# Expert gathers in two stages: permuting the expert numbers apart from the gates, with two moves in the order of the work around it

**Profiler page.** How to read it: one execution, slowest core, us unless ns; L and a number is a source line. 1 busy time by engine, 2 the same in 40 slices (tenths; PEclk the granted TensorE clock), 3 DMA queues, 4 the chain that set the end, 5 groups by cost and what they waited for, 6 DMA issues and landing times. The chain is left out here.

```text
span 3516.5 us, 41806 instructions
## 1 busy us (share of the span) xinstructions
PE 2744.6 (78%) x15534; PEld 1227.2 (35%) x15534; DVE 2085.0 (59%) x4857; ACT 831.7 (24%) x1948; POOL 968.1 (28%) x868
## 2 busy tenths in 40 slices
PE   7999899998757566565689999999986566556564
PEld 4555655564211111111155556555642121011110
DVE  4975641167596676555469566311776957765554
ACT  1126740032322111111111266300322221111111
POOL 0000410013445444444300004000244454444442
PEclk9999999999766655656589999999997675665656
DMA  5231542349999999999942325323599999999997
GB/s 221 100 112 69 196 178 107 134 166 421 420 383 421 421 420 418 421 421 419 397 176 99 113 72 218 144 96 133 221 420 421 403 417 421 421 420 421 420 419 304
DMA packets 134532, 1020.24 MB, mean 290 GB/s; under 512 B 15268, under 2 KB 16996, under 8 KB 24756
## 3 DMA queue, kind: packets, MB, share of 16 engines
q0 software_dynamic: 110592, 805.36, 55.3%
q1 hardware_dynamic: 19864, 199.42, 14.8%
q10 hardware_dynamic: 3872, 12.78, 1.1%
HBM read 1013.40 MB, written 4.10 MB: 289 GB/s over the span
## 5 line engine op out<-in xcount | busy, mean ns | idle before, releaser
L2441 DVE CUSTOM_DVE_ANT_0 arena<-arena 128x1024 f32<-128x1024 f32 x768 | 927.6, 1225 | 557.8 <-DMA arena<-in_experts_dram,arena 554.7
L2014 POOL DMA_INDIRECT arena<-in_experts_dram,arena x768 | 860.1, 1120 | 1225.7 <-PE bank L2249 892.0
L2249 PE MATMUL bank<-arena 128*32 128x512 f32 x3072 | 651.8, 996 | 672.6 <-DVE arena L2453 672.6
L2058 ACT COPY arena<-bank 128x512 f32<-128x512 f32 x544 | 297.5, 593 | 959.7 <-PE bank L2163 915.0
L2249 PEld LDWEIGHTS bank<-arena 128*32 128x32 f32 x3072 | 110.5, 152 | 1113.3 <-DVE arena L2453 856.8
L2163 PE MATMUL bank<-hn,consts 32*32 32x512 f32 x2240 | 339.1, 765 | 0.0
L906 DVE SCALAR_TENSOR_TENSOR arena<-arena,vec 128x399 f32<-128x399 f32 (+1 forms) x576 | 315.4, 626 | 0.0
L1010 PE MATMUL bank<-hT,arena 128*128 128x384 f32 x896 | 293.5, 491 | 10.0 <-PEq L669 10.0
L1691 PE MATMUL bank<-hT,arena 128*128 128x384 f32 x768 | 256.4, 488 | 0.0
L1010 PEld LDWEIGHTS bank<-hT,arena 128*128 128x128 f32 x896 | 171.8, 192 | 129.6 <-issue 13.4
L1854 DVE TENSOR_TENSOR arena<-bank,arena 128x384 f32<-128x384 f32 x32 | 17.8, 558 | 299.9 <-PE bank L1691 299.9
(11 more groups left out here) (276 smaller groups left out, 2842.6 us busy)
## 6 DMA issues: line engine op xcount, KB each, us to landing
arena<-in_w_big_dram SPq DMA_DIRECT2D x84, 2048.0 KB, 8.9
arena<-sums_scratch ACTq DMA_DIRECT2D x24, 512.0 KB, 5.1
arena<-in_experts_dram,arena POOLq DMA_INDIRECT x768, 15.0
arena<-mod_scratch SPq DMA_DIRECT2D x6, 1024.0 KB, 13.2
arena<-in_w_uq_dram SPq DMA_DIRECT2D x6, 768.0 KB, 5.1
arena<-in_w_ukv_dram SPq DMA_DIRECT2D x2, 1024.0 KB, 4.8
arena<-in_h0T_dram SPq DMA_DIRECT2D x2, 1024.0 KB, 6.4
out_new_state_dram<-arena SPq DMA_DIRECT2D x8, 256.0 KB, 3.2
```

Source lines behind the costliest of these rows:

```text
L2014: nc.gpsimd.indirect_dma_start(row(k), None, io["experts"], bass.IndirectOffsetOnAxis(ap=ei[:, t % 2, column(t, n):column(t, n) + 1], axis ...
L2058: K.took(nc.scalar.copy(spread_h[:, SPREAD_PLACES[place], c * 512:(c + 1) * 512], K.bank(name)[:, :]), name)
L2249: mm = nc.tensor.matmul(K.ps[ACC[c]][32 * a:32 * a + 32, :], Z[:, j % 2, a, 28 - 4 * r:60 - 4 * r], rw[:, D + c * 512:D + (c + 1) * 512], ...
L2441: nc.vector.tensor_tensor_reduce(out=U_rows, in0=U_rows, in1=spread_h[:, SPREAD_PLACES[spread_places()[n_use][0]], :], scale=1.0, scalar=0 ...
```

**Starting point.**

| | us |
|---|---|
| median of 3 runs | 3516.64 |
| lowest, highest | 3515.43, 3525.26 |
| the profiled execution's own time | 3518.27 |
| its span | 3516.5 |

**Reference program.**

```python
def peer(h, w_q, keys, u, v):
    def block(hb):                                   # 128 tokens
        q = (hb @ w_q).reshape(PEER_BLOCK, PEER_HEADS, 2, PEER_DQ // 2)
        s = jnp.einsum('thid,ikd->thik', q, keys).astype(jnp.float32)
        s1, i1 = lax.top_k(s[:, :, 0], PEER_TOPK)
        s2, i2 = lax.top_k(s[:, :, 1], PEER_TOPK)
        cand = (s1[..., :, None] + s2[..., None, :]).reshape(PEER_BLOCK, PEER_HEADS, PEER_TOPK * PEER_TOPK)
        sc, ci = lax.top_k(cand, PEER_TOPK)
        e = (jnp.take_along_axis(i1, ci // PEER_TOPK, axis=-1) * N_KEYS
             + jnp.take_along_axis(i2, ci % PEER_TOPK, axis=-1))
        g = jax.nn.softmax(sc, axis=-1)
        act = jax.nn.gelu(jnp.einsum('thkd,td->thk', u[e], hb).astype(jnp.float32), approximate=False) * g
        return jnp.einsum('thk,thkd->td', act.astype(hb.dtype), v[e])
...
    h2 = rmsnorm(x, g_norm2) * (1 + sc2) + sh2
    x = x + gt2 * peer(h2.reshape(b * L, D_MODEL), w_peer_q, peer_keys, peer_u, peer_v).reshape(b, L, D_MODEL)
```

**Modification.**

- The permutation is split. `permute` does 16 or 8 small matmuls per operand as before, but the expert numbers go to a PSUM bank of their own (`ids`) and wait only for the numbers (`ids_in`), and the gates go to another (`perm`) and wait for the gates (`perm_in`).
- VectorE reads the numbers out of PSUM in one copy in place of eight, and GpSimd and ScalarE wait for that copy (`ids` taken) in place of the semaphore `routed`.
- On TensorE the first permutation stands ahead of the third query chunk; before, it stood between its two halves.
- On ScalarE the statistics of the two latent tiles (`deviation(1)`, `deviation(2)`) stand ahead of the copies of the third query chunk and its scores; before, behind them.
- The first batch of the loop has no group of latent queries; the eleventh has two in place of one.

```diff
--- before.py
+++ after.py
@@ -288,6 +288,7 @@
         if step == "PS":
             G.add(("ps", 0, i), "act")
         if step == "PERM":
+            G.add(("ids", 0, 0), "dve")
             G.add(("perm", 0, 0), "dve")
         if step == "SPREAD":
             for c in range(2):
@@ -304,6 +305,7 @@
             G.add(("pq", i), "act")
             use(queries_chunk(i), ("pq", i))
         if step == "PERM":
+            G.add(("ids", t, i), "dve")
             G.add(("perm", t, i), "dve")
         if step == "SPREAD":
             for c in range(2):
@@ -386,7 +388,7 @@
 
 PARTS = [(0, 0), (0, 1), (1, None), (2, None)]
 PART_PIECES = 10
-QUERIES = (1, 1, 2, 1, 2, 1, 2, 1, 2, 1, 1, 1)
+QUERIES = (0, 1, 2, 1, 2, 1, 2, 1, 2, 1, 2, 1)
 QUERY_ORDER = [8, 9, 10, 11, 12, 13, 14, 15, 0, 1, 2, 3, 4, 5, 6, 7]
 FIRST_TODO = len(QUERIES)
 
...
@@ -1995,7 +1997,7 @@
             for t in range(T):
                 for n in range(SLOTS):
                     if n == 0 or (t, n) == (0, SLOTS // 2):
-                        pool.wait_ge(S["routed"], 1 + PARTS.index((t, (1 if n else 0) if t == 0 else None)))
+                        K.wait_taken(pool, ("ids", t, (1 if n else 0) if t == 0 else None))
                     own = t * SLOTS + n
                     k = ROW_OF[own]
                     old = use_before(own)
@@ -2068,12 +2070,12 @@
             for i in range(3):
                 take_out(i)
             soft(0, 0)
-            take_queries(2)
-            take_scores(0, 2)
             act.wait_ge(S["x_added"], 4)
             deviation(1)
             act.wait_ge(S["x_added"], 6)
             deviation(2)
+            take_queries(2)
+            take_scores(0, 2)
             take_queries(3)
             take_scores(0, 3)
             norm2_act_take(K, act, (1, 2))
@@ -2093,7 +2095,7 @@
                             name = ("g2", c, h)
                             K.took(nc.scalar.copy(g2[:, c, h * 512:(h + 1) * 512], K.bank(name)[:, :]), name)
                 if step == "SCORES":
-                    act.wait_ge(S["routed"], 1 + t)
+                    K.wait_taken(act, ("ids", t - 1, 1 if t == 1 else None))
                     act.wait_ge(S["v_done"], last_batch(ROW_S) + 1)
                     if t > 1:
                         act.wait_ge(S["x_out"], t - 1)
@@ -2136,18 +2138,18 @@
                                           start=k == 0, stop=k == KD - 1)
                 K.full(mm)
 
-            def permute(t, i, ready=True):
-                name = ("perm", t, i)
-                if ready:
+            def permute(t, i):
+                n = 1 + PARTS.index((t, i))
+                for v, src in enumerate((e1, ex.rearrange("p a b -> p (a b)"))):
+                    name = ("perm" if v else "ids", t, i)
                     K.wait_bank(pe, name)
-                pe.wait_ge(S["perm_in"], 1 + PARTS.index((t, i)))
-                for v, src in enumerate((e1, ex.rearrange("p a b -> p (a b)"))):
+                    pe.wait_ge(S["perm_in"] if v else S["ids_in"], n)
                     for g in range(4):
                         sel = K.ident.rearrange("p (n g) -> p g n", g=4)[:, g, :]
                         for q in range(4) if i is None else (2 * i, 2 * i + 1):
-                            mm = nc.tensor.matmul(K.bank(name)[32 * g:32 * g + 32, v * P + 32 * q:v * P + 32 * q + 32],
+                            mm = nc.tensor.matmul(K.bank(name)[32 * g:32 * g + 32, 32 * q:32 * q + 32],
                                                   src[:, 32 * q:32 * q + 32], sel, start=True, stop=True)
-                K.full(mm)
+                    K.full(mm)
 
             def spread_out(t, us):
 
@@ -2188,12 +2190,10 @@
             spread_out(0, (0, 1, 2, 3))
             for h, t in OUT_LATER:
                 out(h, t)
+            permute(0, 0)
             K.wait_weights(pe, ("big", W_PQ + 2))
-            K.wait_bank(pe, ("perm", 0, 0))
             K.wait_bank(pe, ("pq0", 2))
-            queries(2, (0, 1))
-            permute(0, 0, False)
-            queries(2, (2, 3))
+            queries(2, (0, 1, 2, 3))
             K.wait_taken(pe, ("pq0", 2))
             scores(0, 2)
             K.wait_weights(pe, ("big", W_PQ + 3))
@@ -2358,8 +2358,12 @@
                     k = steps(nc.vector.scalar_tensor_tensor(out=e1[:, a:e], in0=e1[:, a:e], scalar=float(NKEYS), in1=e2[:, a:e],
                                                              op0=ALU.mult, op1=ALU.add))
                     dve.wait_ge(S["dve_step"], k)
-                    k = steps(nc.vector.tensor_scalar(e1[:, a:e], e1[:, a:e], K.row[:, R_BASE:R_BASE + 1], None, ALU.add))
-                    dve.wait_ge(S["dve_step"], k)
+                    ins = nc.vector.tensor_scalar(e1[:, a:e], e1[:, a:e], K.row[:, R_BASE:R_BASE + 1], None, ALU.add)
+                    if part == parts[-1]:
+                        ins.then_inc(S["ids_in"], 1)
+                        dve.wait_ge(S["ids_in"], 1 + PARTS.index((t, part if t == 0 else None)))
+                    else:
+                        dve.wait_ge(S["dve_step"], steps(ins))
                     yield
 
             def gates(t, part):
@@ -2376,18 +2380,15 @@
             def permuted(t, part):
 
 
-                name = ("perm", t, part)
-                b = K.bank(name)
+                ids, name = ("ids", t, part), ("perm", t, part)
+                a, e = (0, 4) if part is None else (2 * part, 2 * part + 2)
+                n, w = 32 * a, 32 * (e - a)
+                src = [K.bank(x)[:, n:n + w].rearrange("p (q a r) -> p r q a", a=4, r=8) for x in (ids, name)]
+                dst = ei[:, t % 2, n:n + w].rearrange("p (r q a) -> p r q a", r=8, a=4)
+                K.wait_full(dve, ids)
+                K.took(nc.vector.tensor_copy(dst, src[0]), ids)
                 K.wait_full(dve, name)
                 dve.wait_ge(S["masks"], 6)
-                a, e = (0, 4) if part is None else (2 * part, 2 * part + 2)
-                n, w = 32 * a, 32 * (e - a)
-                src = [b[:, v * P + n:v * P + n + w].rearrange("p (q a r) -> p r q a", a=4, r=8) for v in range(2)]
-                dst = ei[:, t % 2, n:n + w].rearrange("p (r q a) -> p r q a", r=8, a=4)
-                for r in range(8):
-                    k = steps(nc.vector.tensor_copy(dst[:, r], src[0][:, r]))
-                dve.wait_ge(S["dve_step"], k)
-                dve.sem_inc(S["routed"], 1)
                 dst = gpm[:, t % 2, n:n + w, :].rearrange("p (r q a) m -> p r q a m", r=8, a=4)
                 for r in range(8):
                     for q in range(e - a):
```

More of the change, by code:

```diff
@@ L644, in took @@
         ins.then_inc(self.S[by + "_took"], 1)
-NAMES = ["perm_in", "masks","psum_full", "act_took", "dve_took", "norm_took", "dve_step", "act_step", "pool_step", "loads", "loads2",
+NAMES = ["perm_in", "ids_in", "masks","psum_full", "act_took", "dve_took", "norm_took", "dve_step", "act_step", "pool_step", "loads", "loads2",
          "loads3", "stores", "mod_scaled", "mod_stored", "stats_sq", "stats_var", "y_summed", "stats_sqrt", "h_ready",
@@ L651 @@
          "y_ready", "yn_ready", "uc_ready", "sq_ready", "ln_std", "ln_ready", "uT_ready", "merged", "x_added",
-         "soft_in", "soft_exp", "x_out", "routed", "dot_done", "gelu_done", "z_ready", "v_done", "spread_ready", "acc_taken", "pads",
+         "soft_in", "soft_exp", "x_out", "dot_done", "gelu_done", "z_ready", "v_done", "spread_ready", "acc_taken", "pads",
          "ctx_loads", "c_landed", "silu_c", "skip_ready", "extra_weights_landed", "norm_rows", "gate_loads", "early_open", "rstd_ready", "mod_done",
```

**Estimate beforehand.** The prediction took DMA to bound the expert stage from the first gather on. Earlier gathers were to win 2.4 us in the first layer and 3.1 in the second, 5.5 together, giving 3511.1 us, range 3506.5 to 3516.5.

**Effect.** About level: a run takes 0.25% more time than it did.

The changed kernel took 3532.66 us (median of 9 runs, 3523.89 to 3537.04) where the kernel before took 3524.22 us in its 9 runs. The ratio is 1.0025, 95% interval 1.0015 to 1.0035: slower by a quarter of a per cent, some 9 us. The profiled execution of the changed kernel (3537.04 us, the longest of the nine) lies 18.7 us above that of before, so its rows show where time goes, not how much the median lost.

The account below looks back on a forecast made before the run.

Parts of the forecast that it names:

- The start of the gathers: First gather of each layer's expert stage: near 760.3, 3.1 us earlier, and near 2507.2, 3.6 us earlier; worth 5.5 us together.
- The third chunk of the context tile's queries, and all behind it, 1.8 us later: TensorE, first layer: third query chunk waits behind both permutations, delaying fourth chunk, latent norm and first gelu by some 1.8 us.
- The eleventh gather 1.4 us later: First layer: the gather issued at 785.66, when the first batch's sum frees its buffer, comes about 1.4 us later.
- an engine that doesn't bind: Expert stage: earlier deviations, dropped query group and fewer copies fall on engines that don't bind; no time was given them.
- The ten gathers hold the queue until about 790, so no gap: First layer's DMA queue: ten gathers of 1.05 MB, 2.5 us each at 420 GB/s, keep it busy until about 790.
- the strongest way to the other side: Queue runs empty ahead of the later eleventh gather, weights' tail absorbs the earlier start: 1.4 us per layer, 3519.5 us; no separate chance.

**Why the prediction went wrong.**

The prediction was 3511.1 us, 5.5 us faster, because the gathers would start earlier. The kernel became 0.25% slower (interval 0.15 to 0.35%), some 9 us. The kernel before, too, came out higher in nine runs (3524.22 us) than in the three that the prediction started from (3516.64), which alone would have carried a time 5.5 us below it to 3518.7; the direction was wrong all the same.

**The start of the gathers: right.** It was put 3.1 and 3.6 us earlier. From the end of the gates to the first gather the time fell from 4.43 to 1.09 us in the first layer and from 5.03 to 0.96 in the second, 3.3 and 4.1 us. It was to be worth 2.4 and 3.1 us of DMA time. From 10 us ahead of the end of the gates to 20 us behind, 2.8 us less were lost in each layer, 5.6 us against 5.5.

**"The third chunk of the context tile's queries, and all behind it, 1.8 us later": roughly right.** It ended 2.1 us later (767.50 against 765.42), 0.6 of them because the gates too ended later.

**"The eleventh gather 1.4 us later": wrong, it was 4.4, and this is the step that failed first.** The eleventh gather is the first that needs a buffer back, and it waits for the sum of the first batch. Of the 4.4 us the third chunk gave 2.1; the sum's no longer waiting for the query group gave back 0.3. The rest had been put at nothing, 0.9 us in a bank and 1.7 in the clock. The extra PSUM bank turned the rotation, so that the first batch's spread (the small matmuls that lay out rows of the tokens) waited 0.89 us for the copies of the latent norm. And the dropped query group was counted as work on an engine that doesn't bind, when it had kept TensorE busy: without it TensorE stood idle 3.21 us, the granted clock showed 0.50 (1.2 GHz) in the stretch 788 to 794 us, and the first sum took 3.64 us in place of 1.92. The Trainium skill, in the page "TensorE: Matmul & The Clock Gate", section "HAM oscillation — how this bites in real kernels", describes this: waits between bursts of matmuls bring the array back to half its clock, so that the next burst starts slow. This trace agrees, with 3.64 against 1.92 us.

**"The ten gathers hold the queue until about 790, so no gap": nearly right in its time, wrong in what followed.** The sum given does not yield 790 (760.3 + 10 x 2.5 is 785.3), but the queue did stay full until about 789, as 1.05 MB of weights went through it too. The eleventh gather came at 790.04, not near 787, and the queue moved 33 GB/s from 790 to 791, nothing from 791 to 792: between 788 and 794 us the DMA share was 0.53. An earlier start and a later first return of a buffer use the same slack from both sides. Between the first and the eleventh gather 22.2 us had passed; 24.0 us in another run cost nothing, 25.8 came with 1.0 us lost, 27.5 with 2.5 us, and the changed kernel needed 29.4 and 30.6, with 7.0 and 4.8 us lost 20 to 60 us behind the first gather. By its own figures the prediction moved this distance to some 27 us in each layer, so that by these runs a gap of some 1 to 3 us per layer (an estimate) would have come even then. The empty queue had been named as the strongest way to the other side and priced at 1.4 us per layer.

**Not in the sum at all: waits inside the loop.** 100 to 200 us behind the first gather the changed kernel lost 4.3 and 2.4 us of DMA time, before 0.2 and 0.2. One gather waited 6.8 us for a query group that had moved (before 0.4), and TensorE's query group waited 2.81 and 1.93 us for VectorE's copy of the numbers, whose bank it had inherited.

**The main cause** is thus that buffers come back late while the queue starts early, so that the DMA queue, full before in these stretches, runs empty: 18.5 us lost 20 to 60 and 100 to 200 us behind the first gathers of both layers, against 0.5. The earlier start gives back 5.6 us. That leaves about 12 us in a profile whose execution was the longest of nine and 18.7 us above that of before; the medians differ by 8.4 us. That lost DMA time is lost time can be read from all profiles: from the second layer's gates to the end the changed kernel took 8.8 us longer and lost 7.8 us more of DMA time, and in all ten kernels profiled beside the one before the two differences agree within 1.0 us. In the first layer's half of this profile 3.4 us of the difference lie behind the last gather, ahead of the second layer's gates; no cause of theirs is shown.

The runs show that no part tried alone does it. With only TensorE's order changed the kernel stayed at a ratio of 1.0004 (0.9993 to 1.0016), with only the query group moved at 1.0008 (0.9997 to 1.0019), with only the split at 1.0001 (0.9990 to 1.0012). ScalarE's new order was not tried alone. The part without which the loss is no longer seen is the split: with the orders and the moved group kept, and numbers and gates permuted together as before, the kernel took 1.0003 (0.9990 to 1.0017), and the time lost in the loop fell from 6.7 to 0.2 us, in the front from 11.9 to 7.8. The two intervals, this one and the changed kernel's 1.0015 to 1.0035, still overlap at their ends. TensorE's wait for the copy of the numbers in the loop (1.93 to 6.02 us) is in both layers of all seven kernels with the split and in none of the four without.

**What fell on the way.** The first theory, that TensorE's idle time ahead of the first sum costs the whole, is refuted: with the query group back the ratio was 1.0017 (1.0007 to 1.0027), with filler matmuls in its place 1.0013 (1.0004 to 1.0022). The cleanest test had the group back and the banks turned so that nothing waited there: the clock stayed at full from the latent norm to the first sum, and the ratio was still 1.0015 (1.0003 to 1.0026). The idle time may have a share of 0.1%, which the intervals don't settle. The second, that the spread's wait for its bank is the split's price, found no support: with a rotation of the banks that takes this wait away the ratio was 1.0028 (1.0016 to 1.0040). But that rotation changes every later partner as well and leaves the wait in the loop (2.85 and 4.90 us), so a small share of the spread's wait is not excluded.

**What stays open.** Which of the split's remaining effects costs, the late copy that holds a bank in the loop or the still earlier start of the queue, was not separated: no run took the loop's wait alone away. The trace of the kernel with only the split shows this wait at 6.02 us and 5.5 us of lost DMA time with a ratio of 1.0001. Nor does lost time in one profile give a median to better than a few us: 200 to 400 us behind the gates all kernels lose from 2.0 to 8.1 us in a layer, the kernel before 8.1 in one and 4.6 in the other.

**What to carry to other kernels.**

Where a saturated DMA queue is fed through a fixed set of buffers, two times count together: when it starts, and when the first buffer comes back. Move the start by x and the queue runs out sooner too, by as much as the earlier start put through it; before crediting x, check that the first reuse has x to spare, and add up every lateness, on each engine, that the change puts ahead of it. An added name in a rotation of PSUM banks changes the partner of every later one: list who inherits which bank, and look for one whose reader runs late. Single parts that measure as nothing may still have spent a common slack.

**What the runs showed of the hardware.**

TensorE's clock fell behind short waits, but not each time. Behind waits of 2.06 and 2.07 us for the expert numbers (and 0.6 us for the gates) the third chunk took 9.04 us in the first layer of the changed kernel with the query group put back, and of the one with filler matmuls in its place, but 7.41 us behind 2.08 us of waiting in the changed kernel itself and behind 2.07 us in the one whose bank rotation was turned. The same wait is followed by either level, so such a loss comes and goes from one layer to the next, and a single profile of it misleads. Keeping TensorE busy ahead of a sum helps only if what is added doesn't itself run at the lower clock: behind a wait of 0.89 us the filler group took 5.41 us in the first layer, and 3.72 behind the same wait in the second.

A gather's data did not move at once. With the queue run down to 33 GB/s, the eleventh gather was issued at 790.04; nothing moved from 791 to 792, and 221 GB/s from 792 to 793.
